# Score products of the first attention block placed between the steps of the last mixer iteration, with its norm one iteration ahead and the folded values made in two halves

## The chip, the cores and the metric

One Trainium2 chip, 8 of its cores. Each core takes one of the 8 prompts (2048 tokens) and 16 of the 128 sample rows; no core talks to another. The metric is the device time of one execution, in microseconds, of the slowest core.

## What is computed

One decoder layer for prompts and samples, with shared weights. Cut to what matters:

```python
h = rmsnorm(x, norm_mix_g)
u, q, k, v, gate, f_low = split(h @ w_in)          # pooling channels and gated linear attention
pool_out = pool_mixer(u)                           # windows 2/4/8/16, mean minus token, per-group map
o, gla_state = gla(q, k, v, log_f, state)          # recurrence over chunks, state carried on
o = rmsnorm(o) * silu(gate)
x = x + concat(pool_out, o) @ w_out
hm = rmsnorm(x, norm_mem_g)                        # second norm
s = (hm @ w_qm) . mem_k / 16                       # 4 heads, 256 memory tokens
x = x + (softmax(s) . mem_v) @ w_om
hf = rmsnorm(x, norm_ffn_g)
x = x + relu(hf @ w_up)**2 @ w_down
y = rmsnorm(x, norm_final_g)
```

## The kernel before, in words

Every engine has a program of its own, written out by hand in the order in which it runs; semaphores tie them together. Activations lie transposed, features on the partitions, tokens along the row; `xT` holds all 2048 + 16 tokens of a core in float32.

**Mixer.** The prompt goes through the mixer in 8 blocks of 256 tokens. An iteration `b` of the loop (`b` from -1 to 6) mixes two blocks: it projects block `b+1` (`qk`, `u`, `v`, `g`, transposes `kt`) and does the recurrence and the output of block `b`: masked scores `sc`, state updates `st`, read-out `o(b, c)` for both halves `c` of the block, the sums of squares `ep` for the norm of the read-out, and the output product `wo(b, 0..3)`, whose results VectorE adds to `xT` (`add_x`). Between the read-out and `wo` lies a chain over three engines: ScalarE's `osquare` and `ep` (results in `rst2`), GpSimd's `gates` (`rst2` times the gate `sg`), VectorE's `mixed` (`mixO`). GpSimd also makes the pooled inputs `pl` of each block. What is left of block 7 is done behind the loop, in a stretch that is written out; there the 16 samples get their output product as well (`s_ep`, `s_wo`).

**Attention.** Keys and queries are folded ahead of time: `A` is the product of `w_qm` and the memory keys, so that the scores of a block of 512 tokens are `hm` times `A`. `s2(b, h)` is that product for block `b` (0 to 3) and head `h`: 16 matmuls of 512 columns, into two banks. ScalarE's `exps` writes `ex`, `ssum` adds over the memory tokens by a product with ones, `inverse` (a logarithm and an exponential) gives `ri`, VectorE's `normalise` scales `ex`. `B` is the product of memory values and `w_om` (`make_B`: 32 matmuls of 512 columns into 16 banks, copied half by VectorE, half by ScalarE), and `out(b, ct)` is `ex` times `B`. The norm ahead of it is `hm(b)`: four squares of `xT` on ScalarE (`sqr2`, into two buffers `sq2`, two of the four at a time), their sums on TensorE (`sums`, 8 matmuls of 512 columns), the root on ScalarE (`root2`, into `rstd2`), eight multiplications on VectorE (`hmid`). The samples need `sqs2`, `nms`, `hms` and the query product `s_q` (`qs`), then the keys are streamed in (`Kt`) one sample at a time. The attention loop over blocks and heads starts with `s2(1, 0)`; each of its 16 steps does a quarter of a block and one sample. The feed-forward part follows.

**Memory.** `hm(0)` lies where the mixer's `hT` buffers lay, `hm(1)` on `sg` and `rst2`, the blocks `ex` on `uT` and the pooling buffers; `B` takes the place of `wout`, `wom` and `wqm` that of the input weights. Six of the eight banks of PSUM are handed out in a ring (`take`): who takes a bank waits until the instruction that empties it, six takes back, is done.

Of the kernel before, what the change touches and what calls it, by code (L numbers as in the profile page):

```python
# [7 lines left out]
BF16 = mybir.dt.bfloat16  # L8
# [7 lines left out]
NS = 16  # L16
# [94 lines left out]
def write_program(counts, final):  # L111
# [47 lines left out]
    with ExitStack() as top:  # L159
# [85 lines left out]
        sq2, rinv = [sq2_0, sq2_1], [ri0, ri1]  # L245
        Vb0, Vb1, qb, qs_bf = row([("Vb0", [128, 2, 1024], BF16), ("Vb1", [128, 2, 1024], BF16), ("qb", [128, 1024], F32),
# [27 lines left out]
        def sync_program(e):  # L274
# [40 lines left out]
            for i in range(8):  # L315
                q.wait_ge(*S.at("ps_out_dve", ("sU", 2 * i + 1)))
# [3 lines left out]
            q.wait_ge(*S.at("ps_out_act", ("u", NBLK - 1, 1)))  # L320
            e.dma_start(out=pool_p, in_=uT[:, :, BLK:BLK + 16]).then_inc(*S.dma("pool_p", 0))
# [27 lines left out]
        def pe_program(e):  # L349
# [153 lines left out]
            def make_B():  # L503
# [71 lines left out]

            p.wait_ge(*S.at("ones", 0))
# [3 lines left out]
            for b in range(-1, NBLK - 1):  # L580
# [32 lines left out]
                kt(nx)  # L613
                if ni > 2:
                    s_outer(i0 + 2)
# [33 lines left out]
            def sums(key, sqb, n_, of):  # L649

                ps = tile(key)
                for qq in of:
                    p.wait_ge(*S.at("sq2", (key, qq)))
                    for c in range(2):
                        i = e.matmul(ps[:, 0:n_], lhsT=ones_bf[:], rhs=sqb[qq % 2][:, c, 0:n_], start=qq == 0 and c == 0, stop=qq == 3 and c == 1)  # L655
                    i.then_inc(*(S.inc("ps_full", key) if qq == 3 else S.inc("sq2_used", (key, qq))))

# [23 lines left out]
            def s_q():  # L681
                ps = take("nms")
                p.wait_ge(*S.at("sq", "ms"))
                mms(ps[:, 0:NS], [ones_bf[:]] * 8, [sqs2[:, c, :] for c in range(8)]).then_inc(*S.inc("ps_full", "nms"))
                p.wait_ge(*S.at("hms", 0))
# [62 lines left out]
            take(("n2", 1), nring)  # L748
            sums(("n2", 1), sq2, NB, (0, 1))
            for h in range(4):  # L750
# [102 lines left out]
        def act_program(e):  # L853
# [148 lines left out]

            sqr_x(0)
# [72 lines left out]
            def sqr2(key, t0, of):  # L1076
                for qq in of:
                    if qq >= 2:
                        a.wait_ge(*S.at("sq2_used", (key, qq - 2)))
                    act(sq2[qq % 2][:], xT[:, 2 * qq:2 * qq + 2, t0:t0 + NB], AF.Square).then_inc(*S.inc("sq2", (key, qq)))  # L1080

# [16 lines left out]

            def root2(b):
                ps = take(("n2", b))  # L1100
                if b:
                    a.wait_ge(*S.at("hm", b - 1))
                root(("n2", b), ps[:, :], rstd2[:], 1024.0)
# [751 lines left out]
```

## Time and profile before

| | |
|---|---|
| three runs | 1018.36, 1021.41, 1022.0 us, median 1021.41 |
| profiled execution | 1021.04 us |
| spans of its cores | 1005.4 to 1019.1 us (core 5, the longest; core 7: 1018.6) |
| TensorE busy (core 7) | 912.0 us, 90% of the span |
| ScalarE, VectorE, GpSimd busy | 463.2, 431.2 and 193.6 us |
| chain that ended last | TensorE 80%, DMA 5%, VectorE 5%, ScalarE 4% |

The span runs from the first to the last instruction; the execution's own time is 1.9 us more. TensorE is the engine to look at; what it waits for is read from the timeline, stretch by stretch. Columns of the profile's rows: PE is TensorE, DVE is VectorE, ACT is ScalarE, POOL is GpSimd, L361 and the like is the line of the program (one helper line makes most matmuls, so a matmul is told by its tiles). In the rows the buffer numbers of names are left out.

### The profile page before, as it was taken

The numbers are of one execution on the slowest core, as the hardware profiler recorded it, in microseconds if no ns is written. First come the engines' busy times: TensorE is split into PE (matmuls) and PEld (weight loads), VectorE is DVE, ScalarE is ACT, GpSimd is POOL, SyncE is SP. The second block draws the span as 40 slices with busy tenths as digits, with TensorE's granted clock in tenths as the row PEclk, the third lists the DMA queues.
The fourth block names the chain that finished last, engine by engine and source line by source line (L and its number), as shares of the span: only waits on it lengthen the run. The fifth ranks groups of instructions, "written<-read, shape, count | busy, mean of one in ns | idle before, by whom it ended". The sixth has DMA issues, their size and how long they took to land.

```text
span 1018.6 us, 17040 instructions; the slowest of 8 cores (1005.4 to 1019.1 us)
## 1 busy us (share of the span) xinstructions
PE 912.0 (90%) x5911; PEld 532.3 (52%) x5911; DVE 431.2 (42%) x965; ACT 463.2 (45%) x819; POOL 193.6 (19%) x246
## 2 busy tenths in 40 slices
PE   2468799998897879999989999999999999999993
PEld 1346677785575533333334555565566556555562
DVE  3235426746755454757474611112221112224444
ACT  2254344644544364666556334343325333345543
POOL 2067056256456100000001000000000000001112
PEclk9779899997989798999999999999999999999997
DMA  8758805301013913656568800440042200001112
GB/s 173 162 110 128 190 26 106 125 23 62 20 46 61 174 41 130 180 142 170 169 163 136 154 1 1 83 83 1 1 83 37 47 1 1 1 1 73 74 74 114
DMA packets 27890, 85.73 MB, mean 84 GB/s; under 512 B 4224, under 2 KB 12704, under 8 KB 22816
## 3 DMA queue, kind: packets, MB, share of 16 engines
q0 software_dynamic: 9280, 42.03, 23.6%
q1 hardware_dynamic: 18528, 42.63, 12.2%
q8 instruction: 49, 0.80, 0.3%
q14 instruction: 33, 0.27, 0.1%
HBM read 113.34 MB, written 13.34 MB: 124 GB/s over the span
## 4 chain that ended last, share of the span: by engine, by line
PE 80%; DMA 5%; DVE 5%; ACT 4%; issue 3%; POOL 1%; DVEq 0%; ACTq 0%; POOLq 0%; SPq 0%
PE ps L361 75%; DMA xT<-xp 4%; PE ps L655 1%; ACT sq L861 1%; DMA mk_p<-stg 1%; POOL rst L1650 1%; ACT ez L861 1%; PE ps L697 1%; DVE hT L1282 1%; PE ps L824 1%; ACT L861 1%; DVE cum L1302 1%; ACT rst L861 1%; DVE S L1282 0%; DVE mixO L1356 0%
## 5 line engine op out<-in xcount | busy, mean ns | idle before, releaser
L361 PE MATMUL ps<-hfT,wup 128*128 128x452 bf16 (+1 forms) x1280 | 227.4, 338 | 0.4 <-DVE hfT L1282 0.4
L361 PE MATMUL ps<-a,wdn 128*128 128x452 bf16 (+1 forms) x1280 | 227.6, 337 | 0.0
L1592 DVE TENSOR_TENSOR xT<-ps,xT 128x452 f32<-128x452 f32 (+1 forms) x160 | 93.8, 588 | 293.7 <-PE ps L361 293.7
L361 PEld LDWEIGHTS ps<-hfT,wup 128*128 128x128 bf16 x1280 | 124.9, 98 | 99.0 <-issue 0.9
L361 PEld LDWEIGHTS ps<-a,wdn 128*128 128x128 bf16 x1280 | 124.1, 97 | 100.3
L861 ACT ACTIVATE rr<-ps 128x452 f32<-128x452 f32 (+1 forms) x160 | 82.0, 513 | 204.7 <-PE ps L361 203.9
L861 ACT ACTIVATE a<-rr 128x452 bf16<-128x452 f32 (+1 forms) x160 | 87.5, 547 | 15.0 <-ACT rr L861 0.4
L361 PE MATMUL ps<-ex,B 128*128 128x512 bf16 x256 | 60.8, 380 | 0.6 <-DVE ex L1487 0.6
L361 PE MATMUL ps<-hm,A 128*128 128x512 bf16 x256 | 59.4, 387 | 0.0
L861 ACT ACTIVATE sq<-xT 128x1024 bf16<-128x1024 f32 (+1 forms) x40 | 47.0, 1213 | 13.5 <-DMA xT<-xp 13.5
L1282 DVE SCALAR_TENSOR_TENSOR junk<-Kt,qb 128x256 bf16<-128x256 f32 x128 | 45.6, 423 | 15.3 <-DMA Kt<-ck 10.2
L361 PE MATMUL ps<-sq,ones_bf 128*128 128x256 bf16 x72 | 12.6, 334 | 41.1 <-ACT sq L861 39.8
L361 PE MATMUL ps<-pl,wout 128*128 128x256 bf16 x256 | 40.1, 281 | 4.5 <-DVE mixO L1356 4.5
L1631 POOL TENSOR_TENSOR tA<-uT 128x271 f32<-128x271 f32 x32 | 20.8, 649 | 122.5 <-ACT uT L918 120.0
L1282 DVE SCALAR_TENSOR_TENSOR hT<-xT,gn,rstd 128x256 bf16<-128x256 f32 x64 | 36.7, 642 | 17.2 <-ACT rstd L861 17.2
L1609 POOL DMA_DIRECT2D Vb<-cv x16 | 8.5, 533 | 182.6 <-PE ps L361 182.6
L861 ACT ACT_TABLE_LOAD x17 | 21.8, 1283 | 45.6 <-PE ps L388 15.3
L361 PEld LDWEIGHTS ps<-hm,A 128*128 128x128 bf16 x256 | 24.5, 100 | 33.7 <-issue 7.3
L1362 DVE TENSOR_TENSOR xT<-ps,xT 128x512 f32<-128x512 f32 x32 | 21.8, 686 | 44.5 <-PE ps L361 44.5
L1494 DVE TENSOR_TENSOR xT<-ps,xT 128x512 f32<-128x512 f32 x32 | 22.0, 688 | 43.1 <-PE ps L361 43.1
L361 PE MATMUL ps<-mixO,wout 128*128 128x256 bf16 x256 | 39.8, 280 | 0.0
L1609 POOL DMA_DIRECT2D wup<-w_up x8 | 4.2, 529 | 185.3 <-PE ps L361 175.9
(214 smaller groups left out, 1213.0 us busy)
## 6 DMA issues: line engine op xcount, KB each, us to landing
Kt<-ck SPq DMA_DIRECT2D x16, 1024.0 KB, 6.5
xT<-xp SPq DMA_DIRECT2D x8, 1024.0 KB, 8.4
Vb<-cv POOLq DMA_DIRECT2D x16, 512.0 KB, 7.7
wup<-w_up POOLq DMA_DIRECT2D x8, 1024.0 KB, 10.1
wdn<-w_down POOLq DMA_DIRECT2D x8, 1024.0 KB, 14.4
y_p<-yH SPq DMA_DIRECT2D x8, 904.0 KB, 3.6
wout<-w_out POOLq DMA_DIRECT2D x1, 2048.0 KB, 17.7
xT<-w_km POOLq DMA_DIRECT2D x1, 2048.0 KB, 30.6
```

Of the source, the lines that this page charges most:

```text
L361: i = e.matmul(out, lhsT=lhs[k], rhs=rhs[k], start=k == 0, stop=k == len(lhs) - 1)
L655: i = e.matmul(ps[:, 0:n_], lhsT=ones_bf[:], rhs=sqb[qq % 2][:, c, 0:n_], start=qq == 0 and c == 0, stop=qq == 3 and c == 1)
L697: e.matmul(ps[:, :], lhsT=id16[:, s:s + 1].broadcast_to([16, 128]), rhs=qs_bf[:, half * 512:(half + 1) * 512], start=True, stop=True).then ...
L824: i = e.matmul(ps[:, 0:n_], lhsT=ones_bf[:], rhs=sq4[b][:, half * 4 + c, 0:n_], start=half == 0 and c == 0, stop=half == 1 and c == 3)
L861: return e.activation(out=out, in_=in_, func=func, **kw)
L1282: return e.scalar_tensor_tensor(out=out, in0=in0, scalar=scalar, in1=in1, op0=op0, op1=op1, **kw)
L1302: i = e.tensor_tensor_scan(out=cum[:, a, :], data0=d0[:], data1=ez[:, a, :], initial=0.0, op0=ALU.mult, op1=ALU.add)
L1362: e.tensor_tensor(out=xv, in0=ps[:, :].rearrange("p (c t) -> p c t", c=2), in1=xv, op=ALU.add).then_inc(*S.inc("ps_out_dve", ("wo", b, j)))
L1494: e.tensor_tensor(out=xv, in0=ps[:, :], in1=xv, op=ALU.add).then_inc(*S.inc("ps_out_dve", ("out", b, ct)))
L1592: e.tensor_tensor(out=xv, in0=ps[:, 0:n_], in1=xv, op=ALU.add).then_inc(*S.inc("ps_out_dve", ("dn", p_, b, ct)))
L1609: e.dma_start(out=dst, in_=src).then_inc(*S.dma(name, key))
L1631: step(e.tensor_tensor(out=dst[:, lo:W], in0=src[:, lo:W], in1=src[:, lo - sh:W - sh], op=ALU.add), gi, k)
```

## The change

1. The norm of attention block 0 is made inside the last iteration of the mixer loop: `sqr2` of block 0 on ScalarE, its first pair into two new buffers `sq2x` that lie on `hT0`, its second into `sq2`; the sums stand behind `kt(7)` on TensorE; the root behind ScalarE's `s_read`; four of the eight multiplications of `hm(0)` behind the third `add_x` of block 6, the other four behind the masks of block 7.
2. The four score products of block 0 stand between the steps of block 7: `s2(0,0)`, `o(7,0)`, `s2(0,1)`, `o(7,1)`, `s2(0,2)`, `ep`, `s2(0,3)`, and ahead of the output product `wo(7,*)` now stand the sums for block 1.
3. `make_B` is cut into two halves, with the sample norm `nms` between them; on VectorE and ScalarE the copies of `B` are cut in the same way.
4. `hm(1)` is made in three pieces on VectorE; ScalarE's steps follow the new order, and the store `pool_p` moves ahead of the last two state stores on SyncE.

```diff
 # TensorE, loop over b
                 kt(nx)
+                if b == NBLK - 2:
+                    take(("n2", 0))
+                    sums(("n2", 0), sq2x, NB, range(4))
                 if ni > 2:
...
 # TensorE, behind the loop, b = 7
             st(b, 0)
             st(b, 1)
+            s2(0, 0)
             o(b, 0)
+            s2(0, 1)
             o(b, 1)
+            s2(0, 2)
+            s_ep()
             ep(b, 0)
             ep(b, 1)
-            take(("n2", 0))
-            sums(("n2", 0), sq2, NB, range(4))
-            s_ep()
+            ssum(0, 0)
+            s2(0, 3)
+            ssum(0, 1)
+            take(("n2", 1))
+            sums(("n2", 1), sq2, NB, range(4))
             for j in range(4):
                 wo(b, j)
             s_wo()
+            ssum(0, 2)
+            ssum(0, 3)
+            make_B(range(2))
+            s_norm_q()
+            make_B(range(2, 4))
+            s_q()
             p.wait_ge(*S.at("ps_out_dve", ("o", b, 0)))
-            take(("n2", 1), nring)
-            sums(("n2", 1), sq2, NB, (0, 1))
-            for h in range(4):
-                s2(0, h)
-                if h == 1:
-                    sums(("n2", 1), sq2, NB, (2, 3))
-                if h:
-                    ssum(0, h - 1)
-            make_B()
-            ssum(0, 3)
-            s_q()
...
 # ScalarE, loop over b
+                if b == NBLK - 2:
+                    a.wait_ge(*S.at("ps_full", ("g", b, 1)))
+                    a.wait_ge(*S.at("ps_out_dve", ("wo", 1, 3)))
+                    sqr2(("n2", 0), 0, (0, 1), sq2x)
...
+                if b == NBLK - 2:
+                    a.wait_ge(*S.at("ps_out_dve", ("k", nx)))
+                    sqr2(("n2", 0), 0, (2, 3), sq2x)
...
+                if b == NBLK - 2:
+                    root2(0)
...
 # ScalarE, behind the loop
+            sqr2(("n2", 1), NB, (0, 1))
             state_bf(b, 0)
+            exps(0, 0)
             osquare(b, 0)
+            exps(0, 1)
             osquare(b, 1)
+            exps(0, 2)
             ep(b, 0)
             ep(b, 1)
             ps = take("sep")
             root("sep", ps[:, 0:64], rsts[:].rearrange("p h s -> p (h s)"), 128.0)
+            inverse(0, 0)
+            exps(0, 3)
+            inverse(0, 1)
+            sqr2(("n2", 1), NB, (2, 3))
+            root2(1)
+            inverse(0, 2)
+            a.wait_ge(*S.at("ps_out_dve", ("wo", 5, 3)))
+            sqr2(("n2", 2), 2 * NB, (0, 1))
...
+            act(sqs2[:], xT[:, :, T:TT], AF.Square).then_inc(*S.inc("sq", "ms"))
+            inverse(0, 3)
             for kt in range(8):
                 ps = take(("B", kt, 1))
                 e.copy(out=B[:, kt, 512:1024], in_=ps[:, :]).then_inc(*S.inc("ps_out_act", ("B", kt, 1)))
+                if kt == 3:
+                    ps = take("nms")
+                    root("nms", ps[:, 0:NS], rstds2[:], 1024.0)
...
 # VectorE, behind the loop
             masked(b, 0)
             masked(b, 1)
+            hmid(0, range(4, 8))
             state(b, 0)
             state(b, 1)
             mixed(b, 0)
             mixed(b, 1)
             s_mix()
-            hmid(0)
-            for j in range(4):
-                add_x(b, j)
+            normalise(0, 0)
+            add_x(b, 0)
+            add_x(b, 1)
+            hmid(1, range(0, 2))
+            add_x(b, 2)
+            hmid(1, range(2, 4))
+            add_x(b, 3)
```

VectorE at the seam of the last iteration and the stretch behind it. In the program before (`hm_130` is block 0, `sc_88` and `sc_89` the masked scores of block 7):

```order
L1362 TENSOR_TENSOR xT<-ps,xT 128x2x256 x4
L1332 TENSOR_TENSOR sc_88<-ps,mask 128x512
L1332 TENSOR_TENSOR sc_89<-ps,mask 128x512
L1345 TENSOR_TENSOR Sf<-ps,Sf 64x256 x2
L1348 TENSOR_TENSOR Sf<-Sf,el 128x256
L1345 TENSOR_TENSOR Sf<-ps,Sf 64x256 x2
L1348 TENSOR_TENSOR Sf<-Sf,el 128x256
```

VectorE, the same place in the changed program:

```order
L1379 TENSOR_TENSOR xT<-ps,xT 128x2x256 x3
L1299 SCALAR_TENSOR_TENSOR hm_130<-xT,gn,rstd_137 128x512 x4
L1379 TENSOR_TENSOR xT<-ps,xT 128x2x256
L1349 TENSOR_TENSOR sc_88<-ps,mask 128x512
L1349 TENSOR_TENSOR sc_89<-ps,mask 128x512
L1299 SCALAR_TENSOR_TENSOR hm_130<-xT,gn,rstd_137 128x512 x4
L1362 TENSOR_TENSOR Sf<-ps,Sf 64x256 x2
L1365 TENSOR_TENSOR Sf<-Sf,el 128x256
```

The eight multiplications of `hm(0)`, which stood behind `mixO` and the samples' `mixS`, now stand on both sides of the fourth add and the masks, ahead of the state updates.

ScalarE ahead of the second pair of squares for block 1, in the changed program (`rst_66` is `ep`, `ri` is `inverse`, `ex_133` the exponentials of block 0; `sq_0` and `sq_1` the pair):

```order
L869 ACTIVATE ex_133<-ps 128x512 x2
L869 ACTIVATE rst_66<-ps 128x512
L869 ACTIVATE rst_66<-rst_66 128x512
L869 ACTIVATE rst_66<-ps 128x512
L869 ACTIVATE rst_66<-rst_66 128x512
L869 ACTIVATE rsts<-ps 128x64
L869 ACTIVATE rsts<-rsts 128x64
L869 ACTIVATE ri_138<-ps 128x512
L869 ACTIVATE ri_138<-ri_138 128x512
L869 ACTIVATE ex_133<-ps 128x512 x2
L869 ACTIVATE ri_139<-ps 128x512
L869 ACTIVATE ri_139<-ri_139 128x512
```

Directly behind these rows comes the second pair of squares for block 1. Before, that pair stood behind four `ex_133` instructions, and TensorE's `wo(7,*)` stood ahead of all sums for block 1 and not behind them.

## Rows read from the trace of the kernel before

**Rows 1.** TensorE's two stretches, core 5. Busy time and instructions per engine, granted clock.
```profile
323.00:344.00 21.00, 12.66 (x66) 7.14 (x64) 11.27 (x22) 10.52 (x16) 5.72 (x5) 0.59 0.86 141
...
392.00:540.00 148.00, 144.39 (x750) 56.35 (x749) 96.81 (x350) 86.05 (x153) 9.10 (x18) 0.99 0.60 163
```
**Rows 2.** Waits of TensorE between 323 and 391.3 us: total, times, longest.
```profile
PE ps L655 <- ACT sq L861: 5.1, 3, 2.9
...
PE ps L446 <- DVE sc L1332: 0.8, 1, 0.8
```
**Rows 3.** Timeline of TensorE: start, duration, instruction, count, idle time before and releaser.
```profile
315.70 0.60 PE L361 MATMUL ps<-pl,wout 128*128 128x256 bf16 x4 [0.84 <-DVE mixO L1356]
...
322.69 0.61 PE L425 MATMUL ps<-q,kiT 128*128 128x128 bf16 x8
...
329.78 1.01 PE L455 MATMUL ps<-osq,ones_bf 128*128 128x256 bf16 x4 [0.84 <-ACT osq L861]
...
338.42 1.01 PE L361 MATMUL ps<-pl,wout 128*128 128x256 bf16 x4 [0.99 <-DVE mixO L1356]
...
348.13 0.25 PE L361 MATMUL ps<-pooleds,wout 128*128 128x16 bf16 x4
...
350.59 7.07 PE L361 MATMUL ps<-hm,A 128*128 128x512 bf16 x32
359.44 0.59 PE L655 MATMUL ps<-sq,ones_bf 128*128 128x512 bf16 x2 [1.78 <-ACT sq L861]
...
360.82 0.78 PE L361 MATMUL ps<-ex,ones_bf 128*128 128x512 bf16 x2
361.39 5.16 PE L361 MATMUL ps<-hm,A 128*128 128x512 bf16 x16
...
366.82 3.62 PE L361 MATMUL ps<-hm,A 128*128 128x512 bf16 x16
...
383.86 5.84 PE L361 MATMUL ps<-wqm,hms 128*16 128x512 bf16 x16 [2.31 <-DVE hms L1282]
...
391.25 3.63 PE L361 MATMUL ps<-hm,A 128*128 128x512 bf16 x16
```
**Rows 4.** Timeline of VectorE, same columns, and one line's durations (min/median/max, ns).
```profile
321.21 0.69 DVE L1362 TENSOR_TENSOR xT<-ps,xT 128x512 f32<-128x512 f32 x1 [1.06 <-PE ps L361]
...
323.57 1.28 DVE L1332 TENSOR_TENSOR sc<-ps,mask 128x512 bf16<-128x512 f32 x2
...
325.71 1.58 DVE L1348 TENSOR_TENSOR Sf<-Sf,el 128x256 f32<-128x256 f32 x1
...
340.28 5.38 DVE L1282 SCALAR_TENSOR_TENSOR hm<-xT,gn,rstd 128x512 bf16<-128x512 f32 x8
...
382.25 1.25 DVE L1282 SCALAR_TENSOR_TENSOR hms<-xT,gn,rstds 128x16 bf16<-128x16 f32 x8 [2.92 <-ACT rstds L861]
...
46.64 3.66 DVE L1282 SCALAR_TENSOR_TENSOR hT<-xT,gn,rstd 128x256 bf16<-128x256 f32 x8 [16.96 <-ACT rstd L861]
...
79.81 5.40 DVE L1282 SCALAR_TENSOR_TENSOR hT<-xT,gn,rstd 128x256 bf16<-128x256 f32 x8
...
L1348 DVE TENSOR_TENSOR Sf<-Sf,el x16: 425/426/1582, 77.4 to 328.9; 128x256 f32<-128x256 f32 x16
```
**Rows 5.** Timeline of ScalarE: squares, a logarithm of a root, copies.
```profile
358.25 2.00 ACT L861 ACTIVATE sq<-xT 128x1024 bf16<-128x1024 f32 x2
...
371.03 0.59 ACT L861 ACTIVATE ri<-ps 128x512 f32<-128x512 f32 x1
...
372.25 1.06 ACT L1158 CAST B<-ps 128x512 bf16<-128x512 f32 x2
```
**Rows 6.** Timeline of GpSimd: the gain on the gates of block 7.
```profile
325.08 1.92 POOL L1655 TENSOR_TENSOR sg<-sg,glag 128x1024 f32<-128x1024 f32 x1
```
**Rows 7.** DMA issues: count, KB each, median us to landing.
```profile
Vb<-cv POOLq DMA_DIRECT2D x16, 512.0 KB, 7.1
...
wqm<-w_qm POOLq DMA_DIRECT2D x1, 2048.0 KB, 29.6
```

More of the change, by code:

```diff
@@ L245, in write_program @@
         sq2, rinv = [sq2_0, sq2_1], [ri0, ri1]
+        sq2x = row([(f"sq2x_{i}", [128, 2, NB], BF16) for i in range(2)], 133888) + sq2
         Vb0, Vb1, qb, qs_bf = row([("Vb0", [128, 2, 1024], BF16), ("Vb1", [128, 2, 1024], BF16), ("qb", [128, 1024], F32),
@@ L315, in sync_program @@
             for i in range(8):
+                if i == 6:
+                    q.wait_ge(*S.at("ps_out_act", ("u", NBLK - 1, 1)))
+                    e.dma_start(out=pool_p, in_=uT[:, :, BLK:BLK + 16]).then_inc(*S.dma("pool_p", 0))
                 q.wait_ge(*S.at("ps_out_dve", ("sU", 2 * i + 1)))
@@ L319, in sync_program @@
                     load_S(i + 2)
-            q.wait_ge(*S.at("ps_out_act", ("u", NBLK - 1, 1)))
-            e.dma_start(out=pool_p, in_=uT[:, :, BLK:BLK + 16]).then_inc(*S.dma("pool_p", 0))
             q.wait_ge(*S.at("S", (NBLK - 1, 1)))
@@ L501, in make_A, with make_B @@
                         i.then_inc(*S.inc("ps_full", key))
-            def make_B():
+            def make_B(of):
                 p.wait_ge(*S.at("w_om", 0))
                 p.wait_ge(*S.at("mvT", 3))
-                for h in range(4):
+                for h in of:
                     for mt in range(2):
@@ L574, in s_wo, with sums @@
                 i.then_inc(*S.inc("ps_full", "swo"))
+            def sums(key, sqb, n_, of):
+                ps = tile(key)
+                for qq in of:
+                    p.wait_ge(*S.at("sq2", (key, qq)))
+                    for c in range(2):
+                        i = e.matmul(ps[:, 0:n_], lhsT=ones_bf[:], rhs=sqb[qq % len(sqb)][:, c, 0:n_], start=qq == 0 and c == 0, stop=qq == 3 and c == 1)
+                    i.then_inc(*(S.inc("ps_full", key) if qq == 3 else S.inc("sq2_used", (key, qq))))
             p.wait_ge(*S.at("ones", 0))
@@ L646, in pe_program @@
                     s_norm()
[L649 to L656, printed above, removed]
             def s2(b, h):
@@ L1001, in s_read, with sqr2, root2 @@
                 e.copy(out=oS[:, :, 2 * i:2 * i + 2], in_=ps[:, 0:8].rearrange("p (h s) -> p h s", h=4)).then_inc(*S.inc("ps_out_act", ("so", i)))
+            def sqr2(key, t0, of, bufs=sq2):
+                for qq in of:
+                    if qq >= len(bufs):
+                        a.wait_ge(*S.at("sq2_used", (key, qq - len(bufs))))
+                    act(bufs[qq % len(bufs)][:], xT[:, 2 * qq:2 * qq + 2, t0:t0 + NB], AF.Square).then_inc(*S.inc("sq2", (key, qq)))
+            def root2(b):
+                ps = take(("n2", b))
+                if b:
+                    a.wait_ge(*S.at("hm", b - 1))
+                root(("n2", b), ps[:, :], rstd2[:], 1024.0)
             sqr_x(0)
@@ L1097, in inverse @@
                 act(rinv[h % 2][:], rinv[h % 2][:], AF.Exp, scale=-1.0).then_inc(*S.inc("rinv", (b, h)))
[L1099 to L1103, printed above, removed]
             def root3(b):
@@ L1158, in act_program @@
                 e.copy(out=B[:, kt, 512:1024], in_=ps[:, :]).then_inc(*S.inc("ps_out_act", ("B", kt, 1)))
-            inverse(0, 3)
-            a.wait_ge(*S.at("ps_out_dve", "swo"))
-            act(sqs2[:], xT[:, :, T:TT], AF.Square).then_inc(*S.inc("sq", "ms"))
-            ps = take("nms")
-            root("nms", ps[:, 0:NS], rstds2[:], 1024.0)
+                if kt == 3:
+                    ps = take("nms")
+                    root("nms", ps[:, 0:NS], rstds2[:], 1024.0)
             for half in range(2):
@@ L1444, in dve_program @@
                         add_x(b, j)
+                if b == NBLK - 2:
+                    hmid(0, range(4))
                 if b + 2 < NBLK:
@@ L1531, in dve_program @@
             s_mix()
-            hmid(0)
-            for j in range(4):
-                add_x(b, j)
+            normalise(0, 0)
[5 more added lines that the diff above has]
+            add_x(b, 3)
             v.wait_ge(*S.at("hT", "s"))
             add_s("swo")
-            hmid(1)
-            for hh in range(3):
-                normalise(0, hh)
+            normalise(0, 1)
             for kt_ in range(8):
@@ L1544, in dve_program @@
                 e.tensor_copy(out=B[:, kt_, 0:512], in_=ps[:, :]).then_inc(*S.inc("ps_out_dve", ("B", kt_, 0)))
-            v.wait_ge(*S.at("ps_out_dve", "swo"))
-            scale_rows("nms", 2, xT[:, :, T:TT], hms, rstds2[:], "hms", 0)
+                if kt_ == 3:
+                    v.wait_ge(*S.at("ps_out_dve", "swo"))
+                    scale_rows("nms", 2, xT[:, :, T:TT], hms, rstds2[:], "hms", 0)
+            hmid(1, range(4, 8))
+            normalise(0, 2)
             for b in range(4):
```

63 lines of the change are left out of this document (24 added, 39 removed).

## Prediction

> **What bounds the kernel now.** I read the spans first: core 5 ends last, at 1019.1 us, and all that follows is of core 5. The next view is the share of TensorE in each stretch and its clock. From 323 to 344 us of the span TensorE is busy 12.66 of 21 us, at a granted clock of 0.59; in the 148 us from 392 it is busy 144.39 us at 0.99 [rows 1]. So the stretch between the last mixer iteration and the first step of the attention loop is the weak one, and around it TensorE is the bound. The waits of TensorE there [rows 2] show small stalls one after the other: squares for the norm, the state cast and more. There are eight of them, from 5.1 us down to 0.8, and they add up to 15.6 us.
>
> The timeline of TensorE [rows 3] gives the place of each. The `wo` products of iteration 6 end at 322.69, the first score product of block 0 starts at 350.59, the query product of the samples at 383.86, and `s2(1,0)`, from which on the loop runs nearly without a gap, at 391.25. After that the kernel is the same in both versions, and TensorE is busy at the full level [rows 1]. So the question is when `s2(1,0)` starts. The rows also give the price of the lower level of the clock (1.2 GHz, granted 0.5): a matmul of 512 columns costs (7.07 - 3.62)/16 = 0.216 us at the full level, 16 of them 3.46 us of TensorE's time and 3.62 with the tail of the last. At 383.86, behind a wait of 2.31 us, 16 take 5.84 us, and at 361.39, behind waits of 1.78 and 0.35 us, 5.16 us [rows 3].
>
> **Work that stays.** The change removes no matmul of this stretch. It can only fill the stalls, which are 15.6 us, and save what the low clock costs. That makes a ceiling: 15.6 + 2.2 at the query product (5.84 - 3.62) + 1.5 at 361.39 (5.16 - 3.62) + at most half of the 12.66 us busy before 344, 6.3, is under 26 us.
>
> **Iteration 6.** Eight summing matmuls of 512 columns now stand behind `kt(7)`, 8 x 0.216 = 1.73 us. TensorE waited 0.84 us for `mixO` soon behind them [rows 3], so 0.9 us is left on the path. ScalarE makes the four squares and the root. A pair of squares takes 2.0 us and the two steps of a root 1.2 us [rows 5]; the first pair lies in front of a cast, the root in front of the silu, and both find ScalarE idle there. The second pair may push the `vbf` copy by some tenths of a microsecond; the gates and `mixO` behind it are wanted 0.9 us later than before, so nothing is added.
>
> **hm(0) is what the first score product waits for.** VectorE starts the third `add_x` at 321.21 and needs 0.6 us before the next can start [rows 4]; with the 0.9 us it is done at 322.7. Then four `hm` instructions at 5.38/8 = 0.67 us (2.7), the fourth add (0.6), both masks (1.2) and four more `hm` (2.7): 329.9. TensorE starts `sc` at 322.69 + 0.9 and needs about 0.9 us for `sc` and `st`: 324.5. It waits some 6 us in front of `s2(0,0)`, and the state updates of block 7, and with them `o(7,1)`, are queued behind `hm` on VectorE.
> `hm` reads two tensors of SBUF, like `Sf<-Sf,el`, which took 1.58 us at 325.71 where the median of its 16 executions is 0.43, while GpSimd ran `sg` from 325.08 to 327.00 [rows 4, 6]. Eight `hT` instructions of this kind took 3.66 us with GpSimd idle for the most part and 5.40 us beside its pooling steps [rows 4]. Here the first four `hm` run from 322.7 to 325.4 and `sg` starts at 325.1. Bounds: nothing, if VectorE is always first; 2.2 us, if the fourth `hm` waits for the whole of `sg`. Spread over four instructions the `hT` rows give (5.40 - 3.66)/2 = 0.9 us; GpSimd only issues two DMAs for a part of that time, so I take 0.7. hm(0) is ready at 330.6, the product starts at 330.75.
> The Trainium skill, SBUF — State Buffer, "SBUF: two separate sides", says that whoever of a VectorE operation with two SBUF inputs and a GpSimd operation starts first holds the shared ports for its whole length and the other stands still. By that rule the whole 2.2 us could fall due here, and the `Sf` row agrees with it (1.58 us, ending with `sg`). The sum would then end 1.5 us later, at 1013.1.
>
> **From there to wo.** After 6 us of idle time I take the clock to be low, and price `s2(0,0)` with the nearest row, the 5.84 us at 383.86: 336.55. `o(7,0)` 0.45, `s2(0,1)` 3.46, `o(7,1)` 0.45 (its state has long been cast), `s2(0,2)` 3.46, `s_ep` and `ep` 0.5: 344.9. ScalarE can start on `ep` behind the last `exps` at 345.2. Before, `ep` started on TensorE at 329.78 and `wo` at 338.42, 8.6 us, with the load of a function table in it that now falls earlier [rows 3]. So this chain alone, from 344.4, would release `wo` at 353.0 at the latest. But in front of `wo` on TensorE now stand all sums of `n2,1`, and their last squares come late on ScalarE: four `ep` steps 2.45 (twice the 1.22 us of the pair that starts at 371.03; 347.65), the small `sep` 0.46, `inverse(0,0)` 1.22, `exps(0,3)` 1.05 (two instructions at about 0.53, as the copies of `B`) with the product there at 349.0, `inverse(0,1)` 1.22: 351.6. From the start of such squares to the end of the sums it took 2.57 us before (358.25 to 360.82) [rows 3, 5]. `wo` starts at 354.2, and TensorE has stood still for about 3 us.
>
> **From wo to s2(1,0).** `wo` 7.0 (as from 315.70 to 322.69 in iteration 6), `s_wo` 1.6 (348.13 to 350.59, less four summing matmuls), two row sums 0.87 (four matmuls of 512 columns) [rows 3]. For the clock behind the stall I add 1.7 us (the 1.5 us at 361.39 and 0.2 at the sum in front of it). 365.4. `make_B` needs six free banks: the first five products take 2.15 us, the sixth needs the bank of `sum(0,3)`, which ScalarE frees only behind `inverse(0,2)` 1.22, two squares 1.9, the sample squares 0.2 and a logarithm 0.6, counted from 365.2: 369.2. From there ScalarE does the exponential 0.6, four copies at 0.53 and the `nms` root 0.5; VectorE `hms` 1.25 and one more copy 0.6; TensorE the last two products 0.9 [rows 4, 5]. That is 6.0, to 375.15. A stall of 1.8 us like the one at 357.66 is in it, so again 1.7 for the clock: 376.9. Query product 3.46: 380.3. And 1.6 us to `s2(1,0)` as before (389.70 to 391.25): 381.9. The first copies and `hm(1)` fit: VectorE ends its four copies at about 376 and four `hm` at 379.
> The DMAs: `wqm` is issued just ahead of `sg` at 325.08 and lands 29.6 us later, at 354 [rows 6, 7], and `wom` is issued in front of it; they are needed at 377 and 365, so neither is late even if `hm` holds GpSimd up by the 2.7 us of its four instructions. `pool_p`, moved ahead of two state stores on SyncE's queue, waits for the copy of `u(7,1)`, which is made before the states of the last samples are: nothing. The value loads wait for the last `wo` product, which now ends at 363, and take 7.1 us to land [rows 7]: they are there before the loop starts.
>
> **Sum.** 391.25 - 381.9 = 9.4 us earlier, against the profiled execution's own 1021.04 us (1019.1 us span). 1021.0 - 9.4 = 1011.6. That execution lies 0.4 us under the median of the three runs, 1021.41. Half a per cent, 5.1 us, is about what a measurement can tell from no change.
>
> **Rivals.**
> 1. *The clock is spared more often.* The 5.84 us become 3.46, both 1.7 us fall away and VectorE never waits for GpSimd: 6.4 us more gain, 1005.2. For it: before each of the two later stalls TensorE has several microseconds of dense work. Against: the stall in front of `s2(0,0)` is twice as long as the longest before, 2.9 us. With half of it the time is 1008. Chance 0.22 for 1005 to 1008.5, and 0.06 for still less (the ceiling of 25 us stands far off).
> 2. *The gain is eaten by the clock and the port.* `hm` waits for `sg` (1.5 us over my 0.7) and the clock stays low for `s2(0,1)` and `s2(0,2)` too, as it did for most of the stretch from 323 to 344 [rows 1], when TensorE did little: 6.9 us more. 1020.0. Against it: the work after 330.75 is dense, and of the 16 matmuls at 383.86 the excess, 2.2 us, is that of ten at half speed: the rest had the full clock back. Chance 0.10.
> 3. *Slower.* The low level lasts from 330 to the query product. Four score products 13.8, `wo` 7.0, `B` 6.9, query product 3.5 are 31 us at the full level; at half they cost 31 more, of which 5.7 are in my sum: 1037. It decides from 9.4 us of full-rate work on, beyond what I have priced, i.e. with three more products at the low level. Neither row of 16 dense matmuls behind a wait has all of them at the low level (that would be 6.9 us). Chance 0.04.
> The forecast itself, 1008.5 to 1015.5, has 0.58.
>
> **How the numbers follow.** The likeliest case gives 1011.6. The range from 1005 to 1017 leaves out 0.06 below and a little over 0.1 above. Faster by over 0.5% is under 1016.3: 0.06 + 0.22 + 0.58 and a third of rival 2, 0.89. Within: 0.07. Slower: 0.04.
>
> **What would show it.** In the profile after: an idle of 5 to 7 us on TensorE ahead of the first `hm,A` products, ended by `hm`; an `hm` instruction of well over 0.67 us beside `sg`; the clock at 0.5 over most of `s2(0,0)`; a wait of 2 to 3 us for `sq` ahead of `wo`; a wait of about 2 us inside `make_B` that ends with a ScalarE `ri` instruction; no wait for `wqm` or `Vb`. The prediction is wrong if the loop's own stretch, which I count as unchanged at 160 us, changes by more than 2 us, or if the stretch before iteration 6 does.

## Result and the profile after

The median fell from 1021.06 us (four executions, 1018.36 to 1022.0) to 1008.33 us (four, 1007.18 to 1009.22). The ratio is 0.9879, with a 95% interval of 0.9857 to 0.99: 12.7 us faster, where 9.8 against the earlier median were forecast. The profiled execution took 1008.48 us. Its slowest core is core 7, so core 7 of before (1018.6 us) is what I set beside it. On the chip of runs one to five below, single cores were slowed down in many executions, so where it matters I give the median span of the cores with a granted clock of 0.945 or more, beside that of before on the same chip. The first view is the list of cores.

```profile
core: us from the first to the last instruction, mean granted TensorE clock
...
core 5: 997.2 us, clock 0.967
core 6: 1003.2 us, clock 0.958
core 7: 1006.7 us, clock 0.960
```

TensorE is busy for 905.9 us of the span of 1006.7 (90%), so its busy time fell by 6.1 us, although it has the same matmuls to do. The waits of TensorE from the masked scores of block 7 to `s2(1,0)`, 322.2 to 380.1 us, answer to [rows 2]. Columns: total, times, longest.

```profile
PE ps L363 <- DVE hm L1299: 7.7, 1, 7.7
PE ps L584 <- ACT sq L869: 2.4, 1, 2.4
PE ps L363 <- ACT ri L869: 1.6, 1, 1.6
PE ps L363 <- DVE B L1568: 0.4, 1, 0.4
PE ps L363 <- ACT B L1177: 0.2, 1, 0.2
```

Before, these were ten waits in eight groups, the longest of 2.9 us. Now there are five, but one alone is 7.7 us, and the sum only fell from 15.5 to 12.3. The timeline of TensorE on core 7, which answers to [rows 3], shows where.

```profile
322.23 0.61 PE L427 MATMUL ps<-q,kiT 128*128 128x128 bf16 x8
...
330.94 6.05 PE L363 MATMUL ps<-hm,A 128*128 128x512 bf16 x16 [7.67 <-DVE hm L1299]
...
337.27 3.62 PE L363 MATMUL ps<-hm,A 128*128 128x512 bf16 x16
...
341.17 3.62 PE L363 MATMUL ps<-hm,A 128*128 128x512 bf16 x16
...
345.52 3.62 PE L363 MATMUL ps<-hm,A 128*128 128x512 bf16 x16
...
352.85 1.96 PE L584 MATMUL ps<-sq,ones_bf 128*128 128x512 bf16 x4 [2.42 <-ACT sq L869]
354.60 1.06 PE L363 MATMUL ps<-pl,wout 128*128 128x256 bf16 x4
...
368.85 1.02 PE L363 MATMUL ps<-wom,mvT 128*128 128x512 bf16 x4 [1.60 <-ACT ri L869]
...
374.82 3.62 PE L363 MATMUL ps<-wqm,hms 128*16 128x512 bf16 x16
...
380.02 3.63 PE L363 MATMUL ps<-hm,A 128*128 128x512 bf16 x16
```

The last row is `s2(1,0)`. From the first row to it are 57.79 us; before, on the same core, they were 68.54 (322.22 to 390.76). That is 10.75 us, of which the waits give 3.2. Almost all of the other 7.5 is busy time of TensorE. Three windows of that stretch show it: first before, then after; their busy times add up to 52.8 and 45.5 us. Not all of these 7.3 us is the clock: the eight summing matmuls of block 0's norm (1.91 and 1.96 us before, two groups of four) have left the stretch for iteration 6. At the full level they are 1.7 us (8 x 0.216), so the clock gives about 5.6. Columns: window, length, busy time (and instructions) of TensorE, its weight loads, VectorE, ScalarE and GpSimd, then TensorE's granted clock, DMA share, GB/s.

```profile
322.20:344.00 21.80, 13.47 (x74) 7.85 (x73) 11.79 (x23) 10.51 (x16) 6.06 (x5) 0.61 0.86 155
344.00:360.00 16.00, 13.86 (x138) 8.54 (x137) 3.96 (x7) 4.28 (x6) 1.66 (x3) 1.00 0.98 175
360.00:390.70 30.70, 25.50 (x104) 9.93 (x103) 16.64 (x32) 16.91 (x30) 0.00 (x0) 0.83 0.07 13
```

```profile
322.20:344.00 21.80, 14.13 (x76) 6.65 (x75) 10.94 (x17) 5.66 (x9) 3.10 (x3) 0.77 0.91 145
344.00:360.00 16.00, 13.57 (x79) 7.90 (x78) 4.75 (x12) 9.54 (x17) 2.35 (x1) 0.89 0.34 74
360.00:380.10 20.10, 17.80 (x156) 9.08 (x154) 16.18 (x33) 11.17 (x21) 1.65 (x3) 1.00 0.60 106
```

In the kernel before, small steps between small stalls ran at 0.61, and the end of the stretch at 0.83. After, the first window stands at 0.77 with all its idle time in one piece, and the last at 1.00.

The long wait is for `hm`. These rows answer to [rows 4] and [rows 6]: VectorE, then GpSimd. The first three rows are three of the first four `hm`, shown singly; together the four take 4.88 us.

```profile
321.36 1.14 DVE L1299 SCALAR_TENSOR_TENSOR hm<-xT,gn,rstd 128x512 bf16<-128x512 f32 x1
...
323.09 0.74 DVE L1299 SCALAR_TENSOR_TENSOR hm<-xT,gn,rstd 128x512 bf16<-128x512 f32 x1
323.75 2.49 DVE L1299 SCALAR_TENSOR_TENSOR hm<-xT,gn,rstd 128x512 bf16<-128x512 f32 x1
326.17 0.68 DVE L1379 TENSOR_TENSOR xT<-ps,xT 128x512 f32<-128x512 f32 x1
326.77 1.27 DVE L1349 TENSOR_TENSOR sc<-ps,mask 128x512 bf16<-128x512 f32 x2
327.96 2.72 DVE L1299 SCALAR_TENSOR_TENSOR hm<-xT,gn,rstd 128x512 bf16<-128x512 f32 x4
```

```profile
321.23 0.72 POOL L1668 TENSOR_TENSOR pl<-tB,tA 128x256 bf16<-128x256 f32 x1
322.58 0.64 POOL L1636 DMA_DIRECT2D wom<-w_om  x1 [0.62 <-PE ps L363]
323.22 0.54 POOL L1636 DMA_DIRECT2D wqm<-w_qm  x1
323.77 1.92 POOL L1682 TENSOR_TENSOR sg<-sg,glag 128x1024 f32<-128x1024 f32 x1
```

Two `hm` met an instruction of GpSimd: the first met the last pooling step `pl` and took 1.14 us, the fourth met `sg` and took 2.49. Each ends 0.55 us behind the GpSimd instruction that it met (322.50 and 321.95, 326.24 and 325.69). The two in between, beside the DMA issues, take 0.74 each, and the four with GpSimd idle 2.72 together.

Two more pieces make up the span. The last iteration, from its first masked scores to those of block 7, went from 26.46 to 27.32 us, +0.86 (in the median over the cores from 26.95 to 28.08). And behind `s2(1,0)` the program took 627.84 us before and 626.68 after, although not an instruction of it is changed. The difference stands at one stall of the loop. TensorE before and after:

```profile
517.65 0.19 PE L361 MATMUL ps<-ones_bf,Ebf 128*4 128x1 bf16 x2 [1.74 <-ACT Ebf L861]
517.77 1.88 PE L655 MATMUL ps<-sq,ones_bf 128*128 128x512 bf16 x4
519.59 1.73 PE L361 MATMUL ps<-Vb,Ebf 128*4 128x512 bf16 x4
```

```profile
506.91 0.19 PE L363 MATMUL ps<-ones_bf,Ebf 128*4 128x1 bf16 x2 [1.75 <-ACT Ebf L869]
507.04 1.03 PE L584 MATMUL ps<-sq,ones_bf 128*128 128x512 bf16 x4
508.00 1.02 PE L363 MATMUL ps<-Vb,Ebf 128*4 128x512 bf16 x4
```

The stall is the same, but behind it the sums took 1.88 us in the one and 1.03 in the other. The rest has two lengths: one core of eight before has the shorter one (626.82), all eight of after do (626.66 to 627.26). But in the profile of run four below, which is the changed kernel with one wait added, all eight have the longer one (627.73 to 628.31).

### The profile page after: what moved, and what is told of

Read it like the earlier page. It is cut to its first block, busy times and chain, and to the rows that moved or that the text cites. A ratio compares the mean times of both kernels' runs of the same rounds, so it can differ in the third digit from the quotient of the medians.

```text
span 1006.7 us, 17048 instructions; the slowest of 8 cores (997.2 to 1006.7 us)
## 1 busy us (share of the span) xinstructions
PE 905.9 (90%) x5911; PEld 530.9 (53%) x5911; DVE 432.5 (43%) x965; ACT 463.2 (46%) x819; POOL 193.6 (19%) x246
## 4 chain that ended last, share of the span: by engine, by line
PE 80%; DVE 5%; DMA 5%; ACT 4%; issue 3%; POOL 1%; DVEq 0%; ACTq 0%; POOLq 0%; SPq 0%
PE ps L363 74%; DMA xT<-xp 4%; PE ps L584 1%; ACT sq L869 1%; DMA mk_p<-stg 1%; ACT ez L869 1%; PE ps L704 1%; DVE hT L1299 1%; PE ps L832 1%; POOL rst L1677 1%; DVE cum L1319 1%; DVE hm L1299 1%; ACT L869 1%; DVE S L1299 0%; DVE yH L1299 0%
## 5 line engine op out<-in xcount | busy, mean ns | idle before, releaser
L1751 POOL TENSOR_TENSOR yH<-xT,rstd4a 128x452 f32<-128x452 f32 x6 | 8.2, 1395 | 163.7 <-ACT rstd4a L869 163.7
L363 PEld LDWEIGHTS ps<-ex,B 128*128 128x128 bf16 x256 | 22.7, 98 | 30.9 <-issue 7.2
## 6 DMA issues: line engine op xcount, KB each, us to landing
xT<-w_km POOLq DMA_DIRECT2D x1, 2048.0 KB, 30.6
```

Source lines behind the costliest of these rows:

```text
L363: i = e.matmul(out, lhsT=lhs[k], rhs=rhs[k], start=k == 0, stop=k == len(lhs) - 1)
```

## Experiments

In all of them I read one number, the stretch: the time on each core from TensorE's masked scores of block 7 (`q,kiT`; the seam) to `s2(1,0)`. It was 65.65 to 68.56 us before (67.2 or more on six cores) and 57.15 to 57.79 after. It leaves out the start of the program, which scatters by 10 us between cores (the seam began at 311.4 to 322.7 us before).

**One: the halves of `B` alone, in the kernel before.**

```diff
-            make_B()
             ssum(0, 3)
+            make_B(range(2))
+            s_norm_q()
+            make_B(range(2, 4))
             s_q()
```
ScalarE and VectorE follow, with `rstds2` and `hms` behind their fourth copy.

> The kernel before, with the third part of the change alone: B made in two halves with the sample norm between them, copies cut in the same way, the last row sum ahead of B. My theory: in the kernel before, the end of this stretch held three stalls (1.03, 1.82 and 2.31 us) and 2.2 us of low clock at the query product, 7.4 us together, and cutting B hides most of it. Expected: from the first masked-score product of block 7 to s2(1,0) 63.5 us in place of 68.5, ratio to before about 0.995. The rival says that the gain comes from the score products between the recurrence steps: then this part gives under 2 us (66.5 or more, ratio over 0.998).

Measured: 1021.13 us against 1034.52, ratio 0.990 (0.9839 to 0.996); median span of undisturbed cores 1005.4 against 1011.0. The stretch is 59.0 to 62.1 us, 61.9 or more on five cores: on core 1 67.78 became 62.13, 5.65 less. TensorE on core 1 of this kernel:

```profile
372.22 2.75 PE L361 MATMUL ps<-wom,mvT 128*128 128x512 bf16 x12
375.36 1.02 PE L361 MATMUL ps<-wom,mvT 128*128 128x512 bf16 x4 [0.39 <-DVE B L1551]
376.32 3.62 PE L361 MATMUL ps<-wqm,hms 128*16 128x512 bf16 x16
```

The samples' norm is hidden by the second half of `B`, so the waits of 1.81 and 2.31 us are gone, and the query product behind them takes 3.62 us (before, on the same core, 5.30). More than half of what the stretch gains, 5.9 of 10.6 us in the medians over the cores, needs no interleaving at all.

**Two: the norm one iteration ahead alone.** TensorE, ScalarE and VectorE behind the loop in the old order; only the squares, sums, root and multiplications of `hm(0)` stand where the change puts them.

```diff
-            s2(0, 0)
             o(b, 0)
-            s2(0, 1)
             o(b, 1)
...
             s_wo()
...
+            for h in range(4):
+                s2(0, h)
...
```

> The changed kernel with the norm of block 0 one iteration ahead and hm(0) made around the masks, but the score products, B and everything else in the old order. My theory: the norm was hidden behind the chain ep, gates, mixO before, so moving it saves nothing, while hm(0) now delays the state updates and so o(7,1) by 4.9 + 2.7 us: the stretch from the first masked-score product to s2(1,0) is about 76 us against 68.5, and the ratio to before about 1.007 to 1.009. The rival: the norm was on the path (5.1 us of waits for its squares in the kernel before), the stretch gets shorter, about 64 us, ratio 0.996.

Measured: the stretch was 70.6 to 73.9 us, in the median over the cores 4.5 longer than before, yet the times gave a ratio of 0.9959 (0.993 to 0.9987). One says slower (though by less than expected), the other slightly faster. I ran the same kernel again, on the same chip, against more executions.

> The norm ahead alone, as in the earlier run of it, on another chip and in more rounds. Its profile had the stretch from the first masked-score product of the last iteration to s2(1,0) at 70.6 to 73.9 us against 65.7 to 68.6 before, while its times were 0.4% below before's. Theory A (the stretch is what counts, the earlier times were scatter of that chip): 1 to 5 us slower than before, ratio 1.001 to 1.005, stretch again 70 to 74. Theory B (the norm ahead gives a gain outside the stretch): ratio 0.996 again, and some stretch ahead of the last iteration or behind s2(1,0) is at least 4 us shorter in the trace than before's.

Measured: 1042.72 us against 1037.53. The stretch is 70.8 to 74.0 us again. The least disturbed execution took 1022.85 us, and the median span of undisturbed cores is 1016.5 us (42 of them) against 1009.7 (47). In the first run the same count gives 1017.0 (76) against 1011.0 (64). So the norm ahead alone makes a core 6 to 7 us slower, more than the 1 to 5 that theory A expected, and theory B falls: no part outside the stretch is shorter. The seam begins at 312.6 to 322.2 us, in the median 317.1 (315.8 before), and the rest is 628.1 to 628.6 us. Iteration 6 is 1.0 us longer in the median, which with the +4.5 of the stretch makes most of the 6 to 7. In the first run every one of the 13 executions of before had a core under 0.945 and five of the 13 of this kernel had none, which is where the ratio of 0.996 comes from. TensorE on core 7 of the second run shows the price:

```profile
327.65 0.27 PE L448 MATMUL ps<-sc,vbf 128*128 128x128 bf16 x1 [4.41 <-DVE sc L1344]
...
332.58 0.26 PE L448 MATMUL ps<-sc,vbf 128*128 128x128 bf16 x1 [3.91 <-ACT Sb L944]
...
343.05 1.01 PE L363 MATMUL ps<-pl,wout 128*128 128x256 bf16 x4 [7.56 <-DVE mixO L1368]
```

Masks and state updates are queued behind `hm` on VectorE. The read-out waits 4.41 us for its masked scores (0.77 before) and 3.91 for the state (2.82 before). In front of `wo` stood the eight sums of block 0's norm; they are in iteration 6 now and no longer fill the wait for `mixO`, which is 7.56 us (0.99 before). `wo` starts 20.9 us behind the seam instead of 15.7 on all cores. Behind it they part into two groups, four at 70.8 to 70.9 us and four at 73.8 to 74.0, by the clock: `s2(0,2)`, behind the same waits of 1.78 and 0.35 us, takes 3.62 us on core 0 and 5.30 on core 2. So the +4.5 of the median lies between +3 and +6.

**Three: the changed kernel with `B` whole.** Norm ahead and interleaved products, no halves; the copies on ScalarE and VectorE follow.

```diff
-            make_B(range(2))
+            make_B(range(4))
             s_norm_q()
-            make_B(range(2, 4))
```

> The changed kernel with pass B of the folding whole again, so norm ahead and interleaved products alone. If the parts add up, B's halves are worth the 5.8 us that they gave when made alone: stretch 57.2 + 5.8 = 63.0 us (62 to 64). If the interleaved products had already freed time that B's halves would otherwise give (parts overlap), the stretch is under 61; if B's halves matter more once the products ahead are gone (nothing left to fill B's waits), it is over 65.

Measured: 60.3 to 63.0 us, on undisturbed cores a median span of 1005.2 against 1009.7. On core 3 the stretch is 62.66, and the query product stands behind two of the old waits (the first 1.03 us, 1.81 before) and at the low level:

```profile
369.62 0.34 PE L363 MATMUL ps<-sqs,ones_bf 128*128 128x16 bf16 x8 [1.03 <-ACT sqs L868]
372.27 6.52 PE L363 MATMUL ps<-wqm,hms 128*16 128x512 bf16 x16 [2.31 <-DVE hms L1297]
```

With medians over the cores: 67.8 before, 72.4 with the norm ahead, 62.2 with the products in between as well (and the orders of ScalarE and VectorE that go with them), 57.2 with `B` in halves. That is +4.6, -10.2, -5.0. These steps add up by the way they are taken; what run one adds is that the halves alone gave 5.9, so about 0.9 us of them is shared with the other parts.

**Four: `sg` behind `hm(0)`.** Is it GpSimd that stretches `hm`, and what is it worth?

```diff
+            g_.wait_ge(*S.at("hm", 0))
             gain_gates(NBLK - 1)
```

> The changed kernel, GpSimd's multiplication of the gates of block 7 waits until hm(0) is done (it is needed some 15 us later). My theory: the first four hm instructions took 4.88 us and not 2.7 because the fourth stood still while GpSimd read SBUF. Expected: the four take about 2.8 us, the wait of TensorE ahead of s2(0,0) falls from 7.7 to 5.5 us, the stretch from 57.8 to 55.6. The rival: hm is slow there for another reason (the two weight loads that land at this time, or the first hm waits for the pooling step): the four still take over 4 us and nothing moves.

Measured: 1016.31 us in two executions; the median span of undisturbed cores is 998.4 us against 1011.0. The four `hm` take 3.14 us, not 2.8: the first still meets the pooling step (1.15 us), the others take 0.74 each. The product starts 6.97 us behind the seam instead of 8.71, and the stretch is 53.8 to 54.2 us on seven cores (56.6 on core 3). That is 3.3 us less than after in the median, more than the 1.74 us of the start. The rest is the clock, at `s2(0,0)` (on core 7 5.48 us instead of 6.05) and at `wo`: there the wait for the squares is as long as in the changed kernel (2.40 us, then 0.35), but on core 7 the groups of `wo` behind it take 0.60 us from the first on, where core 3 has 1.06, 1.06 and 0.83. That this second part hangs on where `sg` stands is not shown. `sg` now meets another instruction with two inputs from SBUF. VectorE on core 3:

```profile
321.62 3.14 DVE L1299 SCALAR_TENSOR_TENSOR hm<-xT,gn,rstd 128x512 bf16<-128x512 f32 x4
...
330.08 1.50 DVE L1365 TENSOR_TENSOR Sf<-Sf,el 128x256 f32<-128x256 f32 x1
```

The victim of the wait can be chosen: `Sf` at 1.50 us instead of 0.42 has nobody waiting for it.

**Five: the wait filled.** 26 matmuls of 512 columns into a bank that nobody reads, ahead of `s2(0,0)`; their product is not used. If the low clock behind the wait comes from the idle time, they should bring it back.

```diff
             st(b, 1)
+            p.wait_ge(*S.free(("o", b - 1, 0)))
+            for _ in range(26):
+                e.matmul(psM[:, :], lhsT=ones_bf[:], rhs=A[:, 0, 0:512], ...)
             s2(0, 0)
```

> The changed kernel with 26 products of ones and A (128x512, result not used) on TensorE in the wait ahead of s2(0,0), 5.6 us of work in 7.7 us of idle time. It adds work and computes the same. My theory: s2(0,0) takes 6.05 us because TensorE idled before it and its clock had fallen to the lower level; with the wait filled it takes 3.6 us, the granted clock stays at 1.0, and the stretch falls from 57.8 to 55.4 us although TensorE has more to do. The rival: the clock falls for what the chip draws at this time or by its own rhythm, s2(0,0) still takes over 5.5 us and the stretch stays at 57.8.

Measured: 1006.96 us. The 7.7 us of idle time became 2.06. `s2(0,0)`, on cores 1 and 3:

```profile
327.19 5.30 PE L363 MATMUL ps<-hm,A 128*128 128x512 bf16 x16 [2.06 <-DVE hm L1302]
```

```profile
320.17 3.61 PE L363 MATMUL ps<-hm,A 128*128 128x512 bf16 x16 [2.06 <-DVE hm L1302]
```

On cores 3, 5 and 7 the product ran at the full level (stretch 54.0 to 55.1 us), as my theory expected; on the other five it took 5.30 us and the stretch (56.9 to 57.3) is no shorter than in the changed kernel. The same idle time, to 0.02 us, has the one outcome or the other, as at the `Ebf` stall. Behind 7.7 us of idle time the product is slow on all eight cores (5.59 to 6.05 us), behind 2.06 on five, behind the 0.4 to 0.6 of run six on none: idle time costs clock, and at about 2 us it is open whether it does.

**Six: `hm(0)` earlier.** The first four `hm` stand ahead of the adds of block 6, the others between them, none behind the masks.

```diff
+                if b == NBLK - 2:
+                    hmid(0, range(4))
                 if b >= 0:
                     for j in range(3):
                         add_x(b, j)
+                        if b == NBLK - 2:
+                            hmid(0, (range(4, 5), range(5, 6), range(6, 8))[j])
...
-            hmid(0, range(4, 8))
```

> The changed kernel with hm(0) made earlier on VectorE: the first four multiplications directly behind the copy kT, where VectorE idles 2.8 us, the other four between the adds of iteration 6, so that all eight are done before TensorE has finished st. My theory: in the changed kernel the order on VectorE alone holds TensorE up, and the wait costs 7.7 us and then 2.4 us of low clock at s2(0,0). Expected: s2(0,0) starts 0.9 us behind the first masked-score product in place of 8.7 and takes 3.6 us; the stretch to s2(1,0) falls from 57.8 (57.2 on most cores) to about 47.5. The rival: beside GpSimd's pooling steps each hm is slowed or waits, the adds come late, wo runs out of banks, and under 5 us are left (53 or more).

Measured: 1001.11 us against 1021.03, ratio 0.9788 (0.9763 to 0.9814). The stretch is 46.7 us on six cores (47.96 and 48.39 on two). The product starts 1.41 us behind the seam, and the score products take 3.6. The multiplications now meet GpSimd's pooling steps. On core 3 the first four took 3.66 us on VectorE, from 302.83 on, and on GpSimd:

```profile
303.50 1.10 POOL L1666 TENSOR_SCALAR tB<-uT 128x256 f32<-128x256 f32 x1 [0.16 <-POOL tA L1659]
304.74 1.20 POOL L1669 TENSOR_TENSOR pl<-tA,tB 128x256 bf16<-128x256 f32 x1
...
314.31 1.92 POOL L1683 TENSOR_TENSOR sg<-sg,glag 128x1024 f32<-128x1024 f32 x1
```

The first two rows take 0.85 and 0.72 us in the kernel after. Both engines are held up by some tenths an instruction, where a single long `sg` costs VectorE most of its length: `Sf` took 2.13 us beside it here, 1.7 more than its 0.43.

**Seven: the first `wo` product between the sums for block 1**, so that it starts before the late squares.

```diff
-            sums(("n2", 1), sq2, NB, range(4))
-            for j in range(4):
+            sums(("n2", 1), sq2, NB, (0, 1))
+            wo(b, 0)
+            sums(("n2", 1), sq2, NB, (2, 3))
+            for j in range(1, 4):
                 wo(b, j)
```

> The changed kernel with wo(7,0) between the first and the second half of the sums for block 1. My theory: wo waits for nothing but these sums, whose last squares come late on ScalarE; mixO is ready 2.7 us before wo starts. With wo(7,0) in the 2.4 us of waiting the stretch falls by 1.7 us, from 57.8 to 56.0. The rival: the chain ep, gates, mixO binds just behind, wo(7,0) waits for it instead and the gain is under 0.7 us.

Measured: 1005.64 us, stretch 54.6 to 55.5, 2.1 less in the median. On core 3:

```profile
344.65 0.60 PE L363 MATMUL ps<-pl,wout 128*128 128x256 bf16 x4 [1.56 <-DVE mixO L1375]
...
346.40 1.03 PE L584 MATMUL ps<-sq,ones_bf 128*128 128x512 bf16 x4
```

`wo` waits 1.56 us for `mixO` instead of 2.4 for the squares, and the sums behind it take 1.03 us instead of 1.96: the low level behind that wait is gone too.

**Eight: `inverse(0,3)` ahead of the squares for block 2.**

```diff
             inverse(0, 2)
+            inverse(0, 3)
-            sqr2(("n2", 2), 2 * NB, (0, 1))
```
The squares follow behind the copies of `B`.

> The changed kernel with ScalarE's inverse(0,3) directly behind inverse(0,2), and the two squares for block 2 behind the copies of B. My theory: the 1.6 us wait inside B is for the bank of the last row sum, which ScalarE empties only behind these squares, and hms and the last copies hang on it too. Expected: the wait is gone, the stretch falls by 1.9 us (the squares), from 57.8 to 55.9. The rival: the copies of B on ScalarE and VectorE bind next, and the squares, now ahead of the copies of qs, delay the loop: no change within 0.5 us.

Measured: 1008.24 us, stretch 55.2 to 55.8. The wait of 1.60 us in `make_B` is gone, and the stretch is shorter by little more than it (median 55.4, 57.2 before the edit). The time of the kernel did not fall, 1008.24 us against 1008.33: behind the stretch six cores take 628.0 to 628.4 us, with the low level behind the `Ebf` stall again, and two 626.7 to 626.8. That the squares hold up the loop, as the rival says, is not borne out by those two.

**Nine: the last three together.**

> The three edits together: hm(0) earlier on VectorE, wo(7,0) between the sums, inverse(0,3) ahead of the squares. If the three waits are independent, the stretch falls by 10 + 1.7 + 1.9 us, from 57.8 to about 44.2, and the whole kernel to 0.974 of the kernel before (0.9879 less 13.6 us in 1021). The rival: with the first wait gone the next ones are no longer where they were (ScalarE has the exponentials, the ep steps and the squares to do in less time), and half of the two smaller gains is lost: 46 or more.

Measured: 997.77 us against 1021.03, ratio 0.9763 (0.9743 to 0.9784), the fastest kernel here. The stretch is 43.47 to 43.55 us on all eight cores: 13.8 less than after, where the three edits alone gave 10.5, 2.1 and 1.8.

## Why the prediction was right, and where it was not

The range held the time, and the waits are the ones forecast: one long wait for `hm`, one for the late squares, one in `make_B`, in these places and with these releasers. 1011.6 was 3.1 us above the profiled execution. That difference is made of three parts. The slowest core reached block 7's scores at 322.2 us, and my sum put it at 323.6 (322.69 and the 0.9): 1.4. The stretch behind was 57.8 instead of 58.3: 0.5. The rest was 626.7 instead of 627.9: 1.2. Only the second of the three speaks for the sum, and it is small by luck, as errors inside it cancelled. By its own steps:

- **No matmul removed from the stretch.** Eight were, the sums of block 0's norm, 3.9 us there before. The sum priced them in iteration 6 and added the stretch up without them, so its total does not suffer; the ceiling of 26 us left them out.
- **Iteration 6, +0.9 us.** Measured +0.86 on core 7, +1.1 in the median. The start of the program scatters more than this between cores, which the sum could not know.
- **The port, 0.7 us. This step failed.** It was 2.2, the upper bound: 1.75 by `sg` and 0.40 by the pooling step `pl`, which the sum did not see beside the first `hm`. The `hm` at 323.75 on core 7 took 2.49 us, until 0.55 behind the end of `sg`. I spread the `hT` rows over four instructions, but these rows are of short pooling steps, and `sg` is a single one of 1.92 us. The nearest row was `Sf` with its 1.58 us beside `sg` [rows 4]. The Trainium skill, SBUF — State Buffer, "SBUF: two separate sides", says that of a VectorE operation with two inputs from SBUF and a GpSimd operation the second waits until the first has let go of the shared ports. The `hm` row agrees in the length of the wait; which of the two was first it does not show, as the rows begin 0.02 us apart and `hm`'s is the earlier. Run four took `sg` away and with it 1.74 us, and moved the price to `Sf`. The product started 8.71 us behind the seam, 1.6 later than the 7.2 of my sum (330.75 less 323.6), and the wait of 7.67 us is above the 5 to 7 that I gave as a sign.
- **`s2(0,0)` at 5.84 us.** Measured 6.05 (5.59 to 6.05 over the cores); the other three at 3.62. So of rival 2 the one half came, `hm` waiting for all of `sg`, and the other, the low level for `s2(0,1)` and `s2(0,2)`, did not.
- **`wo` waits for the late squares, about 3 us.** Measured 2.42. It started 32.4 us behind the seam instead of 30.6: 1.6 from the product's start, 0.2 from `s2(0,0)`, 0.4 from the sums (next item), less 0.3 that ScalarE's chain up to the late squares was quicker than priced.
- **The clock at `wo`, 1.7 us behind its start. Mis-sized.** There it was 0.9: the first two groups take 0.86 from start to start (354.60, 355.46, 356.31) and later ones 0.44. As much again fell on the sums ahead of it (1.96 us instead of 1.03), of which my 2.57 us from the squares to the end of the sums held a part (2.93 measured, 351.67 to 354.60).
- **The stall in `make_B`, to 369.2.** Measured 368.85, which is 46.6 us behind the seam instead of 45.6, with 1.60 us for `ri`, as the bank rule of `take` had it. Run eight took it away.
- **The clock at the query product, 1.7 us. This step failed too.** I carried the price of 361.39 over to any stall of about 1.8 us [rows 3]. The product took 3.62 us, behind a wait of 0.43 and, 5 us earlier, the 1.60. At 383.86 it had stood right behind 2.31 us, and another 1.8 were just ahead of these.
- **The loop's stretch, unchanged.** The instructions are, the time is not: 1.2 us less at the `Ebf` stall, within the 2 us that I had allowed. Run four, with the same instructions there, does not have it, so I do not count it as the work of the change; why all eight cores had it here is open.

So `wo` started 1.8 us late, mostly by the port, and from there to `s2(1,0)` it took 25.4 us instead of 27.7, by the clock (0.8 and 1.7, less 0.2 of small change). The errors had opposite signs, and the stretch came out 0.5 us from the forecast. That is luck: the two failed steps are 1.5 and 1.7 us. Rival 1, the clock spared more often, came true in one of its places. The slower rival did not; run two shows a part of the change that is slower when made alone, but by the order of VectorE's and TensorE's work and not by rival 3's low level throughout.

Left open: what decides between the two outcomes behind the same idle time of 1.7 to 2.4 us. In runs two and five the cores of one execution differ there; at the `Ebf` stall they mostly agree within a kernel (slow on seven of eight before and on all eight in run four, on none in after and in run seven). No run was made on what tells them apart.

## What to carry to other kernels

Read a change of several parts as several changes. Here the halves of `B` gave 5 to 6 us with a few lines, while moving the norm ahead cost 4.5 us until the products were there to fill the time. Before an operation of VectorE with two inputs from SBUF is put on the path, look for the longest GpSimd instruction beside it, not for the typical one, and let the pair meet where nobody waits. And where idle time must stay, one long piece ahead of dense work may be cheaper than many small ones: with 8.3 us idle in small stalls TensorE stood at the granted 0.61 over the first window, with 7.7 us in one piece it has 0.77. No run changed this alone, as the dense products came into the window with it; what run six shows is that taking the idle time away is better than either, 10.5 us of the stretch.

## What the runs showed of the hardware

The same stall gave both clocks. Behind 1.74 us of idle time at 517.65 the four sums took 1.88 us, behind 1.75 us in the other kernel 1.03; and in one execution of run five 2.06 us of idle time were followed by 5.30 us of the product on core 1 and 3.61 on core 3. As long as it is open what decides, a term for the clock behind such a stall is a range from nothing to some 1.6 us (3.48 less 1.92 from the sums' start to 521.25 and 508.96, 5.30 less 3.61) and not one price.

Contention between VectorE and GpSimd works both ways with short instructions. Beside the first four multiplications in run six a pooling step of GpSimd took 1.10 us instead of 0.85 and the next 1.20 instead of 0.72, while the four `hm` took 3.66 instead of 2.72. Beside `sg`, one instruction of 1.92 us, the one `hm` that met it bore all of the delay and `sg` none. And a row of VectorE's that meets a GpSimd instruction shows it by its end: `hm` ended 0.55 us behind `pl` and 0.55 behind `sg`, `Sf` 0.29 behind `sg` in the kernel before (327.29 and 327.00, [rows 4, 6]) and in run six. DMA issues of GpSimd cost the `hm` beside them nothing: 0.74 us each, as with GpSimd idle.
